# Capacity classes of a sorted 32-expert MoE: (8, 160), (8, 144), (16, 128) replaced by (8, 160), (5, 144), (19, 128)

## The diff under test

Three of the eight places of the 144-slot class go to the 128-slot class: the experts in places 14, 15 and 16 of the order (counted from 1) have 128 slots each in place of 144. The edges used by the routing, the loop bounds of the expert stage and the positions in the slot table follow from `CLASSES`. The bound on further items stays at 30 (4760 in place of 4712 over 160, rounded up to even), and the slot table of `y` has 9232 rows in place of 9280.

```diff
 N_EXP = 32
 TOP = 4
 ITEM = 160
-CLASSES = ((8, 160), (8, 144), (16, 128))
+CLASSES = ((8, 160), (5, 144), (19, 128))
 assert sum(n for n, cap in CLASSES) == N_EXP and CLASSES[0][1] == ITEM
 MORE = (TOP * SEQ + sum(n * max(0, ITEM - 1 - cap) for n, cap in CLASSES)) // ITEM
 MORE += MORE % 2
```

## The program it belongs to

```python
TOP_K, N_EXPERTS, D_MODEL, D_FF = 4, 32, 1024, 1024
logits = (xt @ router_w + router_b).astype(F32)
top_vals, top_idx = lax.top_k(logits, TOP_K)
gates = jax.nn.softmax(top_vals, axis=-1)
...
counts = jnp.bincount(expert, length=N_EXPERTS)
...
def expert_block(args):
    tok, e = args
    xb = x_pad[tok]
    g = xb @ w_gate[e] + b_gate[e]
    u = xb @ w_up[e] + b_up[e]
    g = jnp.minimum(g, SWIGLU_LIMIT)
    u = jnp.clip(u, -SWIGLU_LIMIT, SWIGLU_LIMIT)
    act = (u + 1.0) * (g * jax.nn.sigmoid(SWIGLU_ALPHA * g))
    return act @ w_down[e] + b_down[e]
```

## Baseline

| what | value |
|---|---|
| time before, median of 3 runs | 2905.76 us (2897.53 to 2906.57) |
| profiled execution, its own time | 2900.24 us |
| its span, instructions | 2898.7 us, 64217 |
| PE, DVE, ACT, POOL busy, share of the span | 85%, 69%, 50%, 16% |
| mean granted TensorE clock | 0.902 |
| HBM traffic over the span | 205 GB/s |

### Profiler output for the unedited kernel

The page is one execution under the profiler, slowest core; times in us unless marked ns, Lnnn a source line. Parts: engine busy times, 40 slices in busy tenths (PEclk is TensorE's granted clock), DMA queues, the critical chain, the costliest instruction groups (busy, mean ns, idle before and its releaser), DMA issues. The chain is left out here.

```text
span 2898.7 us, 64217 instructions
## 1 busy us (share of the span) xinstructions
PE 2460.0 (85%) x25881; PEld 1926.5 (66%) x25881; DVE 1989.8 (69%) x2687; ACT 1450.5 (50%) x2055; POOL 474.6 (16%) x400
## 2 busy tenths in 40 slices
PE   6829999988986787799973999999999999999940
PEld 5714555544554344344443999999999999999940
DVE  4156899888852554122235888888888999999936
ACT  4012332322223332122213787788888899999831
POOL 0071444321300000000004311111010000000013
PEclk9958999999997775699976999999999999999975
DMA  5291432111002212222117999999999999999947
GB/s 185 81 290 52 122 108 81 55 44 41 33 26 89 64 47 72 104 80 87 65 45 213 338 326 324 327 336 341 352 347 354 362 403 399 400 401 401 394 148 275
DMA packets 171750, 594.97 MB, mean 205 GB/s; under 512 B 20368, under 2 KB 26136, under 8 KB 170584
## 3 DMA queue, kind: packets, MB, share of 16 engines
q1 hardware_dynamic: 139640, 487.90, 46.6%
q0 software_dynamic: 31968, 105.12, 10.7%
HBM read 510.37 MB, written 82.58 MB: 205 GB/s over the span
## 5 line engine op out<-in xcount | busy, mean ns | idle before, releaser
L1953 DVE SCALAR_TENSOR_TENSOR e_w<-e_raw,e_w 128x2048 f16<-128x2048 f32 x384 | 876.2, 2289 | 119.3 <-ACT e_w L1949 114.9
L1949 ACT ACTIVATE e_w<-e_raw 128x2048 f16<-128x2048 f32 x384 | 739.0, 1937 | 148.5 <-PE e_acc L2113 98.3
L2113 PE MATMUL e_acc<-e_xT,e_w 128*128 128x128 f16 (+2 forms) x12288 | 764.4, 224 | 5.7 <-ACT e_yT L2309 2.1
L2113 PEld LDWEIGHTS e_acc<-e_xT,e_w 128*128 128x128 f16 x12288 | 754.4, 98 | 8.0 <-DVE e_w L1953 2.3
L2113 PE MATMUL e_acc<-e_a,e_w 128*128 128x128 f16 (+2 forms) x6144 | 385.6, 225 | 3.7 <-DVE e_a L2209 3.7
L2113 PEld LDWEIGHTS e_acc<-e_a,e_w 128*128 128x128 f16 x6144 | 376.8, 98 | 3.9 <-DVE e_w L1953 3.9
L880 PE MATMUL a_ps_x<-a_fw,xnT 128*128 128x512 f16 x840 | 201.8, 382 | 0.0
L880 PE MATMUL a_ps_l<-a_fw,xnT 128*128 128x512 f16 x792 | 190.2, 383 | 9.6 <-ACT a_fst L773 9.6
L661 DVE MAX8 a_top<-a_score 128x8 f32<-128x272 f32 (+6 forms) x224 | 188.6, 842 | 5.8
L662 DVE MATCH_REPLACE8 a_score<-a_top,a_score 128x272 f32<-128x272 f32 (+6 forms) x224 | 184.9, 826 | 0.0
L880 PEld LDWEIGHTS a_ps_l<-a_fw,xnT 128*128 128x128 f16 x792 | 78.2, 101 | 93.8 <-issue 19.7
(11 more groups left out here) (292 smaller groups left out, 3094.8 us busy)
## 6 DMA issues: line engine op xcount, KB each, us to landing
e_raw<-in_w_gate SPq DMA_DIRECT2D x128, 1024.0 KB, 8.2
e_raw<-in_w_up SPq DMA_DIRECT2D x128, 1024.0 KB, 7.0
e_raw<-in_w_down SPq DMA_DIRECT2D x128, 1024.0 KB, 7.3
scratch_y<-a_start SPq DMA_DIRECT2D x8, 2400.0 KB, 16.7
scratch_proj<-a_fst POOLq DMA_DIRECT2D x68, 256.0 KB, 2.3
a_fraw<-in_w_in POOLq DMA_DIRECT2D x16, 1024.0 KB, 6.1
m_gate<-scratch_proj SPq DMA_DIRECT2D x8, 1024.0 KB, 4.9
scratch_y<-e_yr POOLq DMA_DIRECT2D x16, 512.0 KB, 7.5
```

The source lines that it names most:

```text
L1949: act.activation(w[:, n % RING, 0, :, :], raw[:, n % RAW, :, :], ACT.Copy, scale=WS).then_inc(s_hi, 1)
L1953: dve.scalar_tensor_tensor(out=w[:, n % RING, 1, :, :].rearrange("p k f -> p (k f)"), in0=raw[:, n % RAW, :, :].rearrange("p k f -> p (k f ...
L2113: last = pe.matmul(bank[:, o:o + cap], w[:, n % RING, wp, k, f * P:(f + 1) * P], x[:, s * KPB + k, xp, 0:cap], start=first, stop=done)
```

## Expected

The prediction took the expert stage as bound by full TensorE, with VectorE and DMA also full at 128 slots. Three places at 5.6 us made 17 us less: 2905.8 - 17 = 2889 us, range 2881 to 2934 us.

## Timing with the edit

Run time went up by 2.6%.

| | before | after |
|---|---|---|
| median of 5 runs | 2897.53 us (2891.05 to 2906.57) | 2977.48 us (2964.79 to 2982.78) |
| ratio, 95% interval | | 1.0259 (1.0229 to 1.0289) |
| profiled execution, its own time | 2900.24 us | 2964.79 us |
| its span, instructions | 2898.7 us, 64217 | 2963.3 us, 67024 |

The five runs of the kernel before hold the three that gave the median of 2905.76 us above.

A forecast was written before the change was run, and what follows sets the result against it.

The forecast's parts named there:

- its alternative: Expert stage: counts above 128 add 160-slot items; 2932 us with one, 2975 us with two; 0.21 for slower.
- The saving of a narrowed place: Expert stage: an item of 128 slots takes 5.6 us less than one of 144; 17 us less for three.
- the 128-slot rate: Expert stage: 33.9 us an item with its engines already full, expected to stay the same with three more items.
- The price of a further item: Expert stage: each added item of 160 slots costs 43 us, from 624 instructions at 1157 in 80 us.
- That the items stay at 32: Expert stage: places 14 to 16 fit in 128 slots, so no item is added; held likelier, not certain.
- The range: Whole time: 2881 to 2934 us, said to hold the case of one added item.

## Afterwards

### Why the prediction failed, though its alternative gave the time

**The main cause of the measured outcome.** The kernel sorts the 32 experts by their number of rows and runs for each an item, one pass of its weights over a fixed number of slots. The change gives three experts of that order (places 14, 15 and 16) 128 slots in place of 144, and two of the three had more than 128 rows (132 and 131, by the reference's router). Each of these two got a further item of 160 slots for its last 4 or 3 rows, with a full load, split and multiplication of the expert's weights. The profile after shows 408 weight splits in place of 384, 34 items in place of 32. From the first item's store to the last it took 68.6 us longer, which is 2 x 42.7 - 3 x 5.6. With the same classes but these two items not run, the kernel took 2881.78 us, ratio 0.9936 (0.9914 to 0.9957), against 1.0259 (1.0229 to 1.0289) with them.

**The saving of a narrowed place: right.** The prediction took 5.6 us a place from the distance of two finished items in either class (39.5 and 33.9 us) and 17 us for three. Measured by itself, with no further item, three places gave 16.6 us in the expert stage, and one place 5.6 us. It expected the 128-slot rate to hold with three more items, since TensorE, VectorE and the DMA engines were full there already. The rate held: 33.9 us an item before and after. Which of the three sets it was not tested. At a granted clock of 1.00, the level of 2.4 GHz, an item of 160 slots took 42.73 us for 624 TensorE instructions, or 68.5 ns each, one of 144 slots 39.53 us for 624, or 63.3 ns, and one of 128 slots 33.92 us for 600, or 56.5 ns. Each instruction has its own weight load, and 48, 48 and 24 of them are transposes, some of fewer columns, so these are means. They lie within 1.4% of a formula of the Trainium skill, page "TensorE: Matmul & The Clock Gate", section "Back-to-back issue gap": N / 2.4 + 2.5 ns for an isolated matmul of N columns at the warm clock, which is 69.2, 62.5 and 55.8 ns for 160, 144 and 128 columns. The same section's figure for a sustained stream with weight loads, about 81 ns at N = 128, isn't what this trace shows, with 56.5 ns; the measurement decides.

**The price of a further item: right.** It was put at 43 us from the rate of 160-slot items. When the kernel before was made to run two such items that held no useful row, they added 85.2 us to the stage, 42.6 us each.

**That the items stay at 32: wrong.** This was the step that failed: the forecast of 2889 us put the cost of further items at nothing, and two ran, for 85.4 us. The prediction said itself that the 32 items of the kernel before bound only the ninth and the seventeenth count, and not those in places 14 to 16; it then held "likelier, not certain" that they fit, with 0.75 for faster, and nothing in the trace bore this out. What the trace did give leaned, weakly, the other way: counts that fall from at most 144 at place 9 to at most 128 at place 17 lie, in even steps between these bounds, at 134, 132 and 130 in places 14 to 16 (144 - 2 a place), all above 128. That is only an upper line, but the mean of 128 puts the middle of the order, between places 16 and 17, near the cap, so that the places just above the middle would be expected to pass it. The counts were 132, 131 and 128, close to that line.

**The range: too short.** It ended at 2934 us and so held one further item; the prediction's own time for two, 2975 us, is 2.5 us from the measured 2977.48. That closeness is in part luck. The mechanism and the price of that alternative were right, but it adds 69 us to a time before of 2905.8 us, while the medians of the result are 2897.53 and 2977.48 us, 80 us apart. The expert stage grew by 68.6 us; the other 11 us were not traced. Counts of neighbouring places are close to each other, so if one passes the cap the next one tends to, and a range that admitted one had to admit two.

**The chances against the prices.** By the prediction's own numbers a narrowed place gained 5.6 us if it fitted and lost 43 - 5.6 = 37.4 us if not, so that it paid only where it fitted with a chance of more than 37.4 / 43 = 87%. The blind part of the question, and not the well measured part, set the result. Where the edge belongs for this data was shown as well: with seven places of 144 slots the kernel took 2893.35 us, ratio 0.9974 (0.9954 to 0.9994), and with six 2932.01 us, ratio 1.0115 (1.0074 to 1.0156).

### What to carry to other kernels

Where work is padded to fixed capacities and the overflow goes to another pass, the time is a sum of steps in the data and not a line in the capacity: price the step (here 42.7 us for 3 or 4 rows) and the saving (5.6 us), and let their ratio say how sure the fit has to be. The number of executed instructions of one line in the profile gives the number of passes, and so what the data can and can't be; for what it leaves open, compute the counts with the reference's router, or spread the chances over all outcomes. A pass over a fixed number of slots costs the same when none of them holds a row (42.6 us here against 42.7).

### What the runs showed of the hardware

Nothing of the chip was unexpected. The expert stage repeats to about a microsecond: away from the edges of their class, 128-slot items follow each other at 33.9 to 34.1 us in all six profiles, but for one pair of 35.0 and 33.1 us. The stages ahead of it moved the first store by up to 18.1 us (1657.13 to 1675.27), and the time behind the last store moved by up to 8.8 us (94.9 to 103.7). So a comparison of the stage's first and last stores resolved differences of 5.6 us that the whole times show only as a ratio of 0.9974 (0.9954 to 0.9994).

The scatter of the whole times goes with the mean granted clock of the execution. Of 13 runs of the kernel before, the two longest (2912.37 and 2916.07 us) had 0.895, and the others, at most 2904.74 us, 0.899 to 0.902. Within the expert stage the clock read 1.00 before and after, and ahead of it 0.86 in both. What makes it differ from run to run was not tested.
